# A gate rank in four column groups, a full-height expansion, state products in pairs, and another order for the last unit

### What does this kernel compute?

```python
h = RMSNorm(x)
u, q, k, v, og, zr, ga, gb = split(h @ w_in)          # zr has rank 16
loga = log_sigmoid(zr @ w_gk_up + b_gk) / 16          # (T, 256): 4 heads of 64
# gated linear attention, per chunk and head
o = (q*exp(b)) @ S + tril((q*exp(b)) @ (k*exp(-b)).T) @ v
S = exp(b_last) * S + (k*exp(b_last - b)).T @ v       # 64 x 128 per head
x = x + (sigmoid(ga)*A + sigmoid(gb)*B) @ w_out
x = x + (silu(gate) * up) @ w_ffn_out
y = RMSNorm(x) * g_final
```

### Which lines change?

The rank product uses each of its four partition groups for two of the eight tiles, where two groups used to hold the same four-tile sum; this is half as many products. The sum over the groups is now done by the expansion, whose weights are 128 rows high, two sets of 128 columns. The state products of units 2k and 2k+1 are made together in the step of unit 2k, in bank 5, which leaves the rotation (6 to 5 banks); DVE reads its half. The final scaling and store of unit 6 move ahead of the last unit's third piece, and the second part of the last store is issued by SP instead of ACT.

```diff
-        add(('rot', 6))
+        add(('rot', 5))
...
                     add(('dn', (p, gi, 1, u, 256), 256, j1))
+                    add(('ff', p, wait.pop(0)))
                     add(('fq', 2, 768, 256))
...
             if p == 1:
                 add(('fw', order[-1]))
-            add(('ff', p, wait.pop(0)))
+            else:
+                add(('ff', p, wait.pop(0)))
...
-    wgk_s = cs[:, C_GK:C_GK + 128]
+    wgk_s = cs[:, C_GK:C_GK + 256]
...
-                for kk in range(4):
+                for kk in range(2):
                     for g in range(4):
-                        ins = e.matmul(out[32 * g:32 * g + 32, 0:n], lhsT=wzv[:, kk + 4 * (g % 2), :],
-                                       rhs=hT[:, kk + 4 * (g % 2), c0:c0 + n], start=(kk == 0), stop=(kk == 3))
+                        ins = e.matmul(out[32 * g:32 * g + 32, 0:n], lhsT=wzv[:, kk + 2 * g, :],
+                                       rhs=hT[:, kk + 2 * g, c0:c0 + n], start=(kk == 0), stop=(kk == 1))
...
-                    ins = e.matmul(out[:, 0:n], lhsT=wgk_s[64 * c:64 * c + 64, :], rhs=zrT[64 * c:64 * c + 64, 0:n],
+                    ins = e.matmul(out[:, 0:n], lhsT=wgk_s[:, c * 128:(c + 1) * 128], rhs=zrT[:, 0:n],
                                    start=True, stop=True)
...
-                kl = kdm[0][0:SR, 0, :] if u == 'S' else keTM[:, u, :]
+                pair = [] if u != 'S' and u % 2 else [u] if u == 'S' else [u, u + 1]
...
-                elif u < 2:
-                    e.wait_ge(*at('kE', p, u))
...
-                e.wait_ge(*at('vE', p, u))
-                out = bank(('kv', p, u), ('Sf', p, u))
-                for h in range(4):
-                    ins = e.matmul(out[(h % 2) * 64:(h % 2) * 64 + 64, (h // 2) * 128:(h // 2 + 1) * 128],
-                                   lhsT=kl[0:r, h * 64:(h + 1) * 64], rhs=vTM[0:r, us, h * 128:(h + 1) * 128], start=True, stop=True)
-                ins.then_inc(*up('state_mm', 'kv', p, u))
+                for w in pair:
+                    if w in (0, 1):
+                        e.wait_ge(*at('kE', p, w))
+                    e.wait_ge(*at('vE', p, w))
+                if pair:
+                    out = bank(('kv', p, u), ('Sf', p, pair[-1]), 5)
+                    bank_of['kv', p, pair[-1]] = bank_of['kv', p, u]
+                for w in pair:
+                    kl = kdm[0][0:SR, 0, :] if u == 'S' else keTM[:, w, :]
+                    for h in range(4):
+                        o = (w != u) * 256 + (h // 2) * 128
+                        ins = e.matmul(out[(h % 2) * 64:(h % 2) * 64 + 64, o:o + 128], lhsT=kl[0:r, h * 64:(h + 1) * 64],
+                                       rhs=vTM[0:r, ucol(w)[2], h * 128:(h + 1) * 128], start=True, stop=True)
+                    if w == pair[-1]:
+                        ins.then_inc(*up('state_mm', 'kv', p, u))
+                        ev.told['kv', p, w] = ev.told['kv', p, u]
...
-                e.wait_ge(*at('yb'))
-                e.dma_start(out=y_p[1920:2048, 640:1024], in_=yb).then_inc(*up('d_yb', 'd_yb', by=16))
...
                 e.dma_start(out=y_p[1920:2048, 0:640], in_=xg[:, 0:640]).then_inc(*up('d_ya', 'd_ya', by=16))
+                e.wait_ge(*at('yb'))
+                e.dma_start(out=y_p[1920:2048, 640:1024], in_=xg[:, 640:1024]).then_inc(*up('d_yb', 'd_yb', by=16))
...
-    wgk2 = np.zeros((2, 2, 32, 128), np.float32)
-    wgk2[:, :, 0:16] = f(w_gk_up)[0].reshape(16, 2, 128).transpose(1, 0, 2)[:, None]
-    wgk2 = wgk2.reshape(128, 128)
+    wgk2 = np.zeros((4, 32, 256), np.float32)
+    wgk2[:, 0:16] = f(w_gk_up)[0][None]
+    wgk2 = wgk2.reshape(128, 256)
```

More of the change, by code:

```diff
@@ L36 @@
 C_GK = 1074
[L37 to L40, removed]
+C_BG = 1330
+C_PS = 1332
+C_NB = 1336
+NCS = 1338
 BLK = {'S': (SC, SR), 'T': (SC, NS), 'A': (0, 512), 'B': (512, 512), 'X': (0, 364), 'Y': (364, 364), 'Z': (728, 360)}
@@ L1302, in vector_engine @@
                         e.scalar_tensor_tensor(out=Sf[:, c, :], in0=Sf[:, c, :], scalar=dec_before(p, u)[:, c, :],
-                                               in1=pk[:, c * 128:(c + 1) * 128], op0=ALU.mult, op1=ALU.add).then_inc(*up('state', 'Sf', p, u))
+                                               in1=pk[:, (u % 2) * 256 + c * 128:(u % 2) * 256 + (c + 1) * 128],
+                                               op0=ALU.mult, op1=ALU.add).then_inc(*up('state', 'Sf', p, u))
             elif what == 'sR':
```

### Where does the old version spend its time?

How to read it: one execution, slowest core, us unless ns; L and a number is a source line. 1 busy time by engine, 2 the same in 40 slices (tenths; PEclk the granted TensorE clock), 3 DMA queues, 4 the chain that set the end, 5 groups by cost and what they waited for, 6 DMA issues and landing times.

```text
span 900.3 us, 14544 instructions; the slowest of 8 cores (896.3 to 900.3 us)
## 1 busy us (share of the span) xinstructions
PE 870.9 (97%) x4831; PEld 445.8 (50%) x4893; DVE 429.0 (48%) x707; ACT 261.2 (29%) x519; POOL 132.8 (15%) x249
## 2 busy tenths in 40 slices
PE   5899899999999999999999999999999999999996
PEld 2434566664564566456644444444444444444443
DVE  4575665656435322432267665565651422231246
ACT  4563433223222122012235524332231011101123
POOL 5444212002100000100022001120110000000011
PEclk9999999999999999999999999999999999999999
DMA  8964561639808814842694993353762834252503
GB/s 202 218 132 75 86 136 30 96 72 200 146 34 159 193 21 98 158 99 55 121 195 145 218 199 71 59 101 41 135 106 59 146 77 84 48 102 48 94 31 156
DMA packets 56331, 100.15 MB, mean 111 GB/s; under 512 B 40370, under 2 KB 41010, under 8 KB 49092
## 3 DMA queue, kind: packets, MB, share of 16 engines
q0 software_dynamic: 10768, 66.72, 41.9%
q1 hardware_dynamic: 45348, 32.32, 14.0%
q10 hardware_dynamic: 144, 0.20, 0.1%
HBM read 139.33 MB, written 11.53 MB: 168 GB/s over the span
## 4 chain that ended last, share of the span: by engine, by line
PE 89%; DMA 3%; DVE 2%; issue 2%; ACT 1%; POOL 1%; DVEq 0%; ACTq 0%; POOLq 0%
PE ps L698 56%; PE ps L706 30%; DMA xres<-xp 2%; DMA ring<-w_f 1%; POOL gst L1430 1%; PE ps L857 0%; DVE ofb L1325 0%; PE ps L787 0%; DVE gst L1312 0%; PE ps L824 0%; PE ps L776 0%; PE ps L847 0%; ACT sqb L1081 0%; PE ps L940 0%; PE ps L858 0%
## 5 line engine op out<-in xcount | busy, mean ns | idle before, releaser
L698 PE MATMUL ps<-hT,ring 128*128 128x512 bf16 (+3 forms) x2694 | 501.6, 342 | 4.2 <-DVE R L1345 1.5
L698 PEld LDWEIGHTS ps<-hT,ring 128*128 128x128 bf16 x2720 | 260.2, 98 | 227.5 <-issue 8.3
L706 PE MATMUL ps<-ring,R 128*128 128x512 bf16 (+2 forms) x1007 | 221.5, 378 | 1.2 <-issue 0.2
L1391 DVE TENSOR_TENSOR R<-ps,sgt 128x364 bf16<-128x364 f32 (+2 forms) x110 | 65.6, 597 | 234.3 <-PE ps L698 226.7
L706 PEld LDWEIGHTS ps<-ring,R 128*128 128x128 bf16 (+1 forms) x1028 | 100.2, 99 | 120.3 <-issue 4.5
L1119 ACT ACTIVATE sgt<-ps 128x364 f32<-128x364 f32 (+2 forms) x110 | 57.4, 521 | 314.5 <-PE ps L698 314.5
L1400 DVE TENSOR_TENSOR xres<-xres,ps 128x512 f32<-128x512 f32 (+2 forms) x103 | 69.7, 680 | 67.3 <-PE ps L706 67.1
L1088 ACT ACTIVATE sgt<-ps 128x364 f32<-128x364 f32 (+2 forms) x80 | 41.7, 521 | 102.0 <-PE ps L698 71.3
L698 PE MATMUL ps<-R,ring 128*128 128x364 bf16 (+2 forms) x314 | 69.1, 341 | 1.5 <-ACT R L1049 0.6
L951 ACT ACTIVATE R<-xres 128x1024 bf16<-128x1024 f32 (+2 forms) x42 | 44.3, 1055 | 82.8 <-DVE xres L1355 43.5
L1452 POOL DMA_DIRECT2D ring<-w_f x34 | 18.7, 549 | 293.0 <-PE ps L698 193.8
(11 more groups left out here) (135 smaller groups left out, 490.3 us busy)
## 6 DMA issues: line engine op xcount, KB each, us to landing
ring<-w_f POOLq DMA_DIRECT2D x30, 1024.0 KB, 11.4
ring<-w_a POOLq DMA_DIRECT2D x23, 1024.0 KB, 11.6
y_p<-xres SPq DMA_DIRECT2D x15, 512.0 KB, 2.8
xres<-xp POOLq DMA_DIRECT2D x8, 512.0 KB, 12.5
R<-xp SPq DMA_DIRECT2D x8, 512.0 KB, 6.6
xres<-xp SPq DMA_DIRECT2D x8, 512.0 KB, 27.9
ring<-w_f POOLq DMA_DIRECT2D x4, 768.0 KB, 12.2
R<-sgla SPq DMA_DIRECT2D x2, 1024.0 KB, 11.4
```

The lines of the kernel that those rows point to most:

```text
L698: ins = e.matmul(out, lhsT=wk(k), rhs=src[:, k, c0:c0 + n], start=(k == 0), stop=(k == K - 1))
L706: ins = e.matmul(out, lhsT=src[:, k, c0:c0 + r], rhs=rk(k), start=(k == 0), stop=(k == K - 1))
L1391: e.tensor_tensor(out=actb[:, f, c0:c0 + n], in0=ps('fu', *key)[:, 0:n], in1=sgt[si][:, 0:n], op=ALU.mult).then_inc(*up('act', 'act', *key))
```

### What were the times without the change?

| what | value |
|---|---|
| time, median of 3 runs | 901.58 us (900.51 to 939.85) |
| the profiled execution's own time | 902.21 us |
| span of the profiled core (slowest of 8) | 900.3 us |
| PE busy | 870.9 us, 97% |
| DVE busy, ACT busy, POOL busy | 48%, 29%, 15% |
| share of the chain that ended last: PE | 89% |
| granted TensorE clock, cores | 0.996 to 0.998 |
| `zr` products (L776, 128x32 weights, 512 columns) | x64, mean 382 ns each |
| `gk` products (L787, 64x128 weights, float32, 512 columns) | x16, mean 637 ns each |
| state products (L847) | x64, mean 231 ns each |
| last DVE scaling of unit 6 (L1183) | starts 895.45 us, takes 1.28 us |
| y stores in the last 11 us, issue to landing | 512 KB by SP 2.7 us; 320 KB by SP 2.3 us; 192 KB by ACT 4.0 us |

### What happened to the run time?

Run time stayed within half a per cent, up by 0.25%.

| | before | after |
|---|---|---|
| time, median | 902.02 us (12 runs) | 904.08 us (903.3 to 905.26, 12 runs) |
| ratio to before | | 1.0025, 95% interval 1.0016 to 1.0034 |
| span of the profiled, slowest core | 900.3 us | 902.6 us |
| PE busy | 870.9 us | 873.3 us |
| granted clock, cores | 0.996 to 0.998 | 0.995 to 0.998 |

The kernel became about 2.3 us slower (0.25%), outside the range of 896.8 to 902.6 us and on the other side of what was forecast. Ratios leave out the few executions in which one die ran at a lower granted clock; without the one of 939.85 us the median of before is 901.80 us, and the 2.3 us are counted from there.

What follows compares the result with a forecast made beforehand. PE, busy 97% of the span, was taken to bound the kernel. Rank product -2.0, expansion +3.0, state products -1.5 and end -1.5 summed to -2.0 us: 899.5 us, range 896.8 to 902.6.

Steps and rivals of the forecast that it cites:

- The step that failed: PE's PSUM bank rotation: bank 5 leaves with its user, so bank waits change by under 1 us either way.
- strongest counter-case: Five-bank rotation makes PE wait for DVE's late evictions, about half a microsecond per unit; with serial expansion, about 905 us.
- Rank and expansion: Over four 512-column blocks, half the rank products save 2.0 us; the 128-row expansion, its halves no longer parallel, costs 3.0 us.
- Pairs: State products of two units made together: eight visits fewer, each with some 0.2 us of switching, save about 1.5 us.
- The end: Unit 6 stored before the last unit's norm; last piece leaves SP at about 896.0, lands near 898.4: 1.5 us less.

### Why was the prediction wrong?

**The main cause.** The kernel is 0.25% slower because one PSUM bank was taken out of PE's rotation. With everything else as changed but the state products unpaired and six banks in rotation, the kernel took 0.9997 of the time before. Setting the bank apart, with no pair, made that 1.0027: 2.7 us from the bank alone. The rest of the change nearly cancels out. Keeping the pairs and giving the sixth bank back outside the stretch of the state products brought the time to 1.0005.

**The step that failed** was "Bank 5 leaves the rotation, but so does its user, so I expect bank waits to change by under 1 us either way". That is right only while the user is there: with bank 5 set apart and no pairs, nothing changed over the middle of the recurrence (-0.04 and +0.01 us in the two passes). But five banks were set for the whole stretch from behind the first query and key products to the last of the small steps that are spread between the gate products, and in parts of it there are no state products to make room:

- At the start of the second pass's recurrence PE makes queries, scores, transposed keys and pool products one behind the other. The fifth allocation back is the previous query product. DVE ended its two evacuation steps 1.7 us after PE had made it, and the small products between fill only half of that. PE waited 0.90 us, and the stretch grew by 1.06 us on every core.
- Behind the last unit of the first pass gate and branch products alternate, each pair 1.85 us. Going back six allocations, a gate product finds the bank of a gate product, which ACT frees early. Going back five, it finds that of a branch product, which is free only when DVE has merged it. PE waited 1.35 us for one merge, and the stretch grew by 1.24 us unpaired and 1.52 us paired. That ACT's early release is what covered this before was read from the order of the work; that five banks cause the wait was tried, both ways.
- The remaining 0.34 us (0.24 on seven of eight cores, core by core) come ahead of the first pass's first gate product. PE waited 1.5 us for DVE's masked scores there before too; with five banks two pool products and not one are made behind that wait.

The prediction had named this as its strongest counter-case, but as half a microsecond in each unit; there it was zero, and at the two edges over 1 us at a time. (Its price of about 905 us does not follow either: half a microsecond in each of 16 units is 8 us, which on 899.5 us gives 907.5 us.) The Trainium skill, Perfetto Trace Analysis, section Matmul Optimizations, advises that all 8 PSUM banks be leveraged. Both kernels use all 8, but one that waits for a user that is not running is not leveraged, and here that cost 2.7 us, which bears the advice out.

**Rank and expansion: right.** Half as many rank products was to save 2.0 us and the full-height expansion to cost 3.0 us, +1.0 in all. A 512-column block of the rank product fell from 0.98 to 0.55 us, the expansion rose from 1.06 to 1.72 us, and the five blocks together (four of 512 columns, one of 80) lost 0.86 us, by how much later the same PE product started than before (called PE's marks below). The two 64-row halves had indeed run side by side. Not all of it is products: 0.3 us is a longer wait for ACT's copy of the rank product in the first pass (0.5 to 0.8 us), and the two blocks of the second pass, which have no such wait, lost 0.12 us each, not the 0.23 us of the durations, as the dense products ahead of the expansion ended 0.09 us sooner.

**Pairs: the saving was right, but did not last.** 1.5 us were forecast. Each pair takes 0.33 us from the odd unit's step and adds 0.11 us to the even one's: 8 x 0.22 = 1.8 us. But PE gives much of it back where it waits for something that does not move with it: the first pair of the second pass needs the keys of unit 1 as well and waits 0.4 us for ACT's evacuation, and early in the first recurrence PE waits longer for DVE. With the sixth bank restored outside, the recurrences of both passes still gained only 0.44 us net at PE's marks, from the sum -0.64 + 0.43 + 0.33 + 0.44 - 1.00. With bank 5 apart throughout, the state products and their bank cost 1.95 us at PE's marks when paired and 2.6 us unpaired, so the pairs are worth 0.7 us there; the times can't tell the two kernels apart (ratios 1.0025 and 1.0027).

**The end: a third of the forecast.** 1.5 us were forecast, 0.5 us came: from the last down product to the end it took 8.9 us before and 8.4 us after. With unit 6 scaled and stored behind the last unit again, and SP still issuing both parts of the last store, it took 8.1 us, so the store that SP issues is worth 0.8 us and the new order cost up to 0.3 us. The forecast moved DVE's scaling of unit 6 ahead without asking what it overlaps. It now runs for 1.28 us just where POOL sums the last unit's squares, and that sum grew from 0.30 to 1.64 us, in the chain that the last store waits for. The Trainium skill, SBUF - State Buffer, section Who interferes with whom, says that a Vector instruction with two SBUF inputs contends with a GpSimd instruction that reads SBUF. This case's traces agree: POOL's sum starts 0.06 us after DVE's scaling and ends 0.42 us behind it, and takes 0.30 us again once the scaling is moved away.

Added up: +0.86 for rank and expansion, +2.64 for the bank, -0.69 for the pairs with their waits and -0.5 for the end is +2.3 us, as the times say. The bank, which the sum had at nothing, is the largest term; the pairs fell short by 0.8 us and the end by 1.0 us.

### What carries over to other kernels?

A bank set apart costs wherever its user is not running. So count the allocations back to the holder of the bank that a product will get, in each kind of stretch, and see who frees it: with an even count of two alternating products each gets its own kind's bank, with an odd one the fast kind waits for the slow kind's evacuation. Work saved between waits for other engines is real only if the next wait moves with it. And when an operation is moved ahead on one engine, look at what the others do at that time.

### What was not expected of the hardware?

A single pause of PE halved the granted clock, though not on every core. In the run that gave the bank back too early PE sat idle for 3.7 us on all eight cores. On core 4 the stretches around it read (PE, PEld, DVE, ACT and POOL busy, granted clock, DMA share, GB/s):

```profile
151.00:155.00 4.00, 0.45 (x9) 0.27 (x5) 2.17 (x8) 0.47 (x1) 1.27 (x2) 0.85 0.00 0
155.00:159.00 4.00, 3.81 (x13) 1.92 (x14) 0.57 (x2) 0.69 (x2) 1.15 (x2) 0.50 0.16 33
```

Before the pause PE had been busy without a gap. The clock fell from full speed (2.4 GHz) to half (1.2 GHz), and from 161.5 us on products ran at full speed again; four products of 360 columns took 1.36 us instead of 0.77. Cores 1 and 3 went to 0.50 too, and 2, 5 and 6 to between 0.57 and 0.83. Cores 0 and 7 waited the same 3.7 us and kept 1.00 in both stretches. In the kernel that gives the bank back later, where the pause is missing, all eight cores kept full speed here. Between 150 and 198 us core 4 lost 3.9 us to the changed kernel, core 7 only 1.0 us. What set the cores apart was not tried.

The clock also fell behind shorter pauses, on single cores. In the kernel after, core 5 waited 1.40 and 0.59 us for bank releases between 105.5 and 109 us, and then read:

```profile
104.00:108.00 4.00, 2.60 (x21) 1.52 (x20) 2.58 (x8) 2.46 (x6) 1.06 (x1) 1.00 1.07 189
108.00:112.00 4.00, 3.41 (x14) 1.57 (x12) 0.53 (x1) 1.05 (x3) 0.00 (x0) 0.63 0.92 139
```

Eight products of 364 columns took 2.55 us there instead of 1.40, and the core lost 1.6 us more than the median core between 97.7 and 149.2 us. Core 4 had the same two waits (1.40 and 0.62 us) and kept 1.00. The traces of all five kernels that set bank 5 apart have one to three cores with such a drop between 96 and 116 us; those of before and of the unpaired kernel with six banks have none. The medians over the cores leave this out; whether it adds to the time of the slowest core was not tried.
